# Query projection and convolution ahead of the keys' second half; suffix sums and output inside the inverse's steps

## The diff under test

`gdnq` (the delta rule's query projection) moves from behind `gdnv` to ahead of the third half of `gdnk`, and its convolution, SiLU and norms move ahead of the end of `gdnk`; its bank becomes 5. `gate_mem` and `q` change places. The four `z` pieces move from between the inverse's steps to between pieces of `sbv`, in bank 5. The suffix sums move behind `inv_G` and into two dense banks; `sb_out` becomes four steps, one a head, placed among `inv_V`, `inv_A` and `inv_Z`, and `mixers` comes free behind the last of them. Semaphores that stood for "the step before is done" are named anew to fit.

```diff
-        self.own_stage("gdnq", 4, KT, 0, whole=True)
+        self.own_stage("gdnq", 4, KT, 5, whole=True)
...
-        self.own_stage("z", 4, KT, 1, parts=2)
+        self.own_stage("z", 4, KT, 5, parts=2)
...
-        self.weave(["gdnk", "gdnv", "gdnq"], ["q", "gate_mem"], 2, 2)
+        self.weave(["gdnk", "gdnv"], ["gate_mem", "q"], 2, 2)
+        gdnq = self.pieces.pop(self.pieces_of("gdnq")[0])
+        self.pieces.insert(self.pieces_of("gate_mem")[0], gdnq)
...
     step("decay_sums")
+    dense_to("gdnq")
     step("spread_masks")
+    dense(3)
+    step("q_conv")
+    dense(3)
+    step("q_silu")
+    dense(3)
+    step("q_sums")
+    step("q_norms")
     dense_to("gdnk")
...
     step("gdn_bb")
-    dense_to("gdnq")
...
     step("block_parts")
-    fill("sbk", "sbk", "sbk")
-    step("q_conv")
-    fill("sbk")
-    step("q_silu")
-    fill("sbk", "sbk", "sbk")
+    fill("sbk", "sbk", "sbk", "sbk", "sbk")
     step("own_gram")
     fill("sbk", "sbk")
     step("solve_rows")
-    step("q_sums")
     fill("sbk", "sbk")
-    step("q_norms")
     step("mem_scores")
...
     step("conv_taps", H + 2)
-    fill("sbv", "sbv", "sbv")
-    step("sbk_sums")
-    fill("sbv")
+    fill("sbv", "sbv", "z")
     step("sbk_sums_T")
...
+    fill("sbv")
+    step("gdn_vT", 2)
+    fill("sbv")
+    step("gdn_vT", 3)
+    fill("sbv")
+    step("inv_G", 0)
+    fill("sbv")
+    step("inv_G", 1)
     step("sb_suffix")
-    fill("sbv", "sbv")
-    step("gdn_vT", 2)
-    fill("sbv", "sbv")
-    step("gdn_vT", 3)
-    step("inv_G", 0)
-    fill("z")
-    step("inv_G", 1)
-    step("sb_out")
     for t in SERIES:
         step("inv_R", t)
     for t in SERIES:
         step("inv_V", t)
-    fill("z")
+    step("sb_out", 0)
+    step("sb_out", 1)
     for t in SERIES:
         step("inv_A", t)
+    step("sb_out", 2)
     step("inv_Z", 1)
     step("inv_Z", 0)
-    fill("z", "z")
+    step("sb_out", 3)
     step("gdn_update", 0)
...
-        mixers_done = sum(st[0] == "dense" for st in TIMELINE[:TIMELINE.index(("sb_out",))]) + 1
+        mixers_done = sum(st[0] == "dense" for st in TIMELINE[:TIMELINE.index(("sb_out", H - 1))]) + 1
...
-                    pe.matmul(att_tiles[0], neg_tri, sb_sp[:, 0:2, :], start=True, stop=False)
+                    for j in range(2, TT):
+                        wait_emptied(pe, "sbv", j)
+                    pe.matmul(sum_tiles[0], neg_tri, sb_sp[:, 0:2, :], start=True, stop=False)
```

More of the change, by code:

```diff
@@ L44, in __init__ @@
         self.context_stage("gdnv", 512, H, 0)
-        self.own_stage("gdnq", 4, KT, 0, whole=True)
+        self.own_stage("gdnq", 4, KT, 5, whole=True)
         self.context_stage("sbk", 512, H, 0)
         self.context_stage("sbv", 512, TT, 0)
+        self.own_stage("gate_mem", 2, KT, 4)
         self.own_stage("q", 2, KT, 4)
-        self.own_stage("gate_mem", 2, KT, 4)
         self.own_stage("gate_sb", 2, KT, 5)
-        self.own_stage("z", 4, KT, 1, parts=2)
+        self.own_stage("z", 4, KT, 5, parts=2)
         self.own_stage("gate_gdn", 2, KT, 1, parts=2)
@@ L256, in make_timeline @@
     step("gdn_kT", 0)
+    fill("sbk", "gate_sb", "sbk")
+    step("mem_T")
     fill("sbk", "sbk")
-    step("mem_T")
-    fill("sbk")
+    step("mem_out")
+    fill("sbk", "gate_sb")
     step("conv_taps", H)
-    fill("gate_sb")
-    step("mem_out")
-    fill("sbv")
+    fill("gate_sb", "sbv")
+    step("sbk_sums")
     step("conv_taps", H + 2)
-    fill("sbv", "sbv", "sbv")
-    step("sbk_sums")
-    fill("sbv")
+    fill("sbv", "sbv", "z")
     step("sbk_sums_T")
@@ L272, in make_timeline @@
     step("silu", 1)
-    fill("sbv", "gate_sb")
+    fill("sbv", "z", "sbv")
     step("gdn_kT", 2)
     step("sb_scores")
-    fill("sbv")
+    fill("sbv", "z")
     step("sb_exps")
@@ L573, in hybrid_layer_core @@
         sb_z, sb_ex, sb_sp, sb_att, sb_after = key_tiles(0), key_tiles(2), key_tiles(4), key_tiles(6), key_tiles(8, TT - 1)
+        sum_tiles = [a[:, :].rearrange("p (b q) -> p b q", q=QW) for a in dense_banks[2:4]]
         att_tiles = [a[:, :].rearrange("p (b q) -> p b q", q=QW) for a in att]
@@ L710, in own_piece @@
                 if stage == "gdnq":
+                    pe.wait_ge(S["decay_made"], 1)
                     pe.wait_ge(S["own_scaled"], 1)
@@ L814, in _ @@
                     pe.wait_ge(S["q_made"], H + 2)
-                    pe.wait_ge(S["row_bank_1"], BLOCK // 4)
+                    pe.wait_ge(S["decay_made"], 3)
                     for h in range(H):
@@ L833, in _ @@
                     pe.wait_ge(S["q_scaled"], 1)
-                    pe.wait_ge(S["decay_made"], 3)
+                    pe.wait_ge(S["q_norms"], 1)
                     four(pah[1], heads_of(q_copy), None, transpose=True).then_inc(S["q_T_done"], 1)
@@ L848, in _ @@
                     pe.wait_ge(S["sb_after"], 1)
-                    pe.matmul(att_tiles[0], neg_tri, sb_sp[:, 0:2, :], start=True, stop=False)
[L850 to L853, removed]
-                elif what == "sb_out":
-                    pe.wait_ge(S["sb_att"], 2)
-                    for j in range(TT):
[L857 to L862, removed]
+                    for j in range(2, TT):
+                        wait_emptied(pe, "sbv", j)
@@ new lines, in _ @@
+                    pe.matmul(sum_tiles[0], neg_tri, sb_sp[:, 0:2, :], start=True, stop=False)
+                    pe.matmul(sum_tiles[0], neg_ones, sb_after[:, 0:2, :], start=False, stop=True).then_inc(S["sb_summed"], 1)
+                    pe.matmul(sum_tiles[1][:, 0, :], neg_tri, sb_sp[:, 2, :], start=True, stop=False)
+                    pe.matmul(sum_tiles[1][:, 0, :], neg_ones, sb_after[:, 2, :], start=False, stop=True)
+                    pe.matmul(sum_tiles[1][:, 1, :], neg_tri, sb_sp[:, 3, :], start=True, stop=True).then_inc(S["sb_summed"], 1)
+                elif what == "sb_out":
+                    h = i[0]
+                    if h == 0:
+                        pe.wait_ge(S["sb_att"], 2)
+                        for j in range(TT):
+                            wait_emptied(pe, "sbv", j)
+                    for j in range(TT):
+                        ins = pe.matmul(dense_banks[3][:, h * TOK:(h + 1) * TOK], sb_v[:, j, h * DH:(h + 1) * DH],
+                                        sb_att[:, j, h * TOK:(h + 1) * TOK], start=j == 0, stop=j == TT - 1)
+                    if h == H - 1:
+                        ins.then_inc(S["sb_oT"], 1)
@@ L863, in _ @@
                 elif what == "mem_scores":
                     pe.wait_ge(S["head_ready"], MT)
-                    pe.wait_ge(S["q_norms"], 1)
+                    pe.wait_ge(S["row_bank_1"], BLOCK // 4)
                     for h in range(H):
@@ L890, in _ @@
                 elif what == "gdn_gc":
-                    wait_emptied(pe, "gate_mem")
+                    wait_emptied(pe, "q")
                     pe.wait_ge(S["q_T_ready"], 2)
@@ L967, in _ @@
                     else:
-                        wait_emptied(pe, "gate_sb")
+                        wait_emptied(pe, "z")
                     for t in range(2 * k, 2 * k + 2):
@@ L980, in _ @@
                     pe.wait_ge(S["g_kd"], TT)
-                    pe.wait_ge(S["sb_arg"] if t < 2 else S["inv_G_ready"], 2 if t < 2 else t - 1)
+                    pe.wait_ge(S["sb_scaled"] if t < 2 else S["inv_G_ready"], 2 if t < 2 else t - 1)
                     if t == TT - 1:
@@ L1205, in _ @@
                     act.activation(q_tanh, q_y[:, :, :], ACT.Tanh, scale=0.5).then_inc(S["q_made"], 1)
-                elif what == "own_gram":
                     act.wait_ge(S["q_silu"], 1)
                     act.activation(q_sq, q_y[:, :, :], ACT.Square).then_inc(S["q_made"], 1)
+                elif what == "own_gram":
                     act.wait_ge(S["g_own_rows"], 1)
@@ L1243, in _ @@
                            .then_inc(S["sb_att"], 1)
-                elif what == "sb_out":
+                elif what == "sb_out" and i[0] == H - 1:
                     act.wait_ge(S["sb_oT"], 1)
@@ L1588, in _ @@
                         z = sb_z[:, 2 * n:2 * n + 2, :]
-                        dve.tensor_tensor(z, z, att_tiles[n], ALU.add).then_inc(S["sb_arg"], 1)
+                        dve.tensor_tensor(z, z, sum_tiles[n], ALU.add).then_inc(S["sb_arg"], 1)
                 elif what == "mem_scores":
```

## The program it belongs to

```python
h = rms_norm(x, norm1_g)                        # (512, 1024)
gdn_qkv, gdn_z, gdn_a, gdn_b, sb_qkv, mem_q, gate_logits = split(h @ w_in)
gdn_qkv = silu(causal_dwconv(gdn_qkv, conv_w))  # 4 taps; q, k, v of 4 heads x 128
gq, gk = l2norm(gq) * 128 ** -0.5, l2norm(gk)
o_gdn = gated_delta_rule_chunked(gq, gk, gv, g, beta)   # chunks of 64, (I + L)^-1 per chunk
o_gdn = rms_norm(o_gdn) * silu(gdn_z)           # z
# stick-breaking attention, per 128-query block
z = q @ k.T * scale
log_1mb = where(mask, log_sigmoid(-z), 0)
between = cumsum(log_1mb, reverse=True) - log_1mb       # suffix sums
att = where(mask, exp(log_sigmoid(z) + between), 0)
o_sb = att @ v                                  # output
o_mem = softmax(qm @ km.T * scale) @ vm
x = x + (g_gdn * o_gdn @ w_br_gdn + g_sb * o_sb @ w_br_sb + g_mem * o_mem @ w_br_mem) @ w_o
x = x + square(relu(rms_norm(x) @ w_up)) @ w_down
```

## Where the time went without the edit

| | before |
|---|---|
| three timed executions | 374.94, 364.54, 375.55 us |
| the profiled execution's own time | 364.54 us |
| its span, slowest core | 362.7 us |
| cores' spans | 357.4 to 362.7 us |
| PE / DVE / ACT busy | 321.7 / 165.6 / 113.5 us |
| moved by DMA | 82.87 MB |

### Profiler output for the unedited kernel

The page is one execution under the profiler, slowest core; times in us unless marked ns, Lnnn a source line. Parts: engine busy times, 40 slices in busy tenths (PEclk is TensorE's granted clock), DMA queues, the critical chain, the costliest instruction groups (busy, mean ns, idle before and its releaser), DMA issues.

```text
span 362.7 us, 4820 instructions; the slowest of 8 cores (357.4 to 362.7 us)
## 1 busy us (share of the span) xinstructions
PE 321.7 (89%) x1952; PEld 203.4 (56%) x1952; DVE 165.6 (46%) x380; ACT 113.5 (31%) x219; POOL 12.5 (3%) x11
## 2 busy tenths in 40 slices
PE   6599799999999789789999799999868999987774
PEld 6487557656686788676777578964423333322211
DVE  0677483139597508755986910366651110101000
ACT  1859637233322321326354753210010010101000
POOL 0000000100004003000000002000000000000000
PEclk9999999999999658899999999999998999999899
DMA  8999533798940018033366636489999999999993
GB/s 204 323 324 305 183 110 116 230 296 275 287 153 34 1 34 313 1 116 117 116 234 232 231 117 182 169 259 313 346 349 344 342 341 341 351 341 328 323 347 107
DMA packets 12582, 82.87 MB, mean 228 GB/s; under 512 B 1552, under 2 KB 1680, under 8 KB 3216
## 3 DMA queue, kind: packets, MB, share of 16 engines
q1 hardware_dynamic: 12560, 82.57, 68.7%
HBM read 82.30 MB, written 0.26 MB: 228 GB/s over the span
## 4 chain that ended last, share of the span: by engine, by line
PE 65%; DVE 12%; DMA 11%; ACT 8%; issue 2%; SPq 0%; DVEq 0%; ACTq 0%
PE dense L747 18%; DMA mixers<-in_stream 9%; PE dense L669 7%; PE dense L671 7%; PE dense L670 7%; PE mixer L747 5%; PE dense L716 4%; PE mixer L763 3%; DMA slab_G<-in_mem 2%; ACT w_hi L1102 2%; DVE w_lo L1422 2%; ACT mixers L1163 2%; PE mixer L959 1%; PE mixer L941 1%; PE mixer L785 1%
## 5 line engine op out<-in xcount | busy, mean ns | idle before, releaser
L1422 DVE SCALAR_TENSOR_TENSOR w_lo<-ring,small,w_hi 128x512 fp32r<-128x512 f32 x48 | 33.8, 747 | 46.4 <-ACT w_hi L1102 46.4
L669 PE MATMUL dense<-hT,w_hi 128*128 128x512 f32 x96 | 41.1, 428 | 2.2 <-ACTq L1131 1.4
L671 PE MATMUL dense<-hT,w_lo 128*128 128x512 f32 x96 | 38.6, 403 | 0.0
L670 PE MATMUL dense<-hT,w_hi 128*128 128x512 f32 x96 | 38.5, 401 | 0.0
L1102 ACT ACTIVATE w_hi<-ring,small 128x512 fp32r<-128x512 f32 x48 | 32.0, 721 | 2.3 <-PE dense L671 2.1
L669 PEld LDWEIGHTS dense<-hT,w_hi 128*128 128x128 f32 x96 | 18.8, 196 | 11.0 <-issue 7.4
L747 PE MATMUL mixer<-ring,h_own 128*64 128x512 f32 x96 | 22.3, 599 | 0.7 <-DVE small L1487 0.7
L670 PEld LDWEIGHTS dense<-hT,w_hi 128*128 128x128 f32 x96 | 18.9, 197 | 4.0 <-issue 0.5
L671 PEld LDWEIGHTS dense<-hT,w_lo 128*128 128x128 f32 x96 | 18.7, 194 | 4.3
L669 PE MATMUL dense<-w_hi,memT 128*128 128x512 f32 x32 | 13.3, 416 | 5.2 <-DVE w_lo L1422 5.2
L747 PE MATMUL dense<-late_ring,conv_kv 128*64 128x512 f32 x64 | 14.6, 597 | 2.2 <-DMA late_ring<-in_stream 2.2
(11 more groups left out here) (291 smaller groups left out, 503.8 us busy)
## 6 DMA issues: line engine op xcount, KB each, us to landing
ring<-in_stream SPq DMA_DIRECT2D x38, 1024.0 KB, 7.7
late_ring<-in_stream SPq DMA_DIRECT2D x18, 1024.0 KB, 28.8
mixers<-in_stream SPq DMA_DIRECT2D x11, 1024.0 KB, 24.4
slab_G<-in_stream SPq DMA_DIRECT2D x6, 1024.0 KB, 28.1
slab_G<-in_x SPq DMA_DIRECT2D x4, 512.0 KB, 14.0
ring<-in_stream SPq DMA_DIRECT2D x3, 512.0 KB, 9.0
slab_G<-in_mem SPq DMA_DIRECT2D x2, 512.0 KB, 6.6
const<-in_consts SPq DMA_DIRECT2D x1, 584.0 KB, 19.4
```

The costliest lines, as they stand in the source:

```text
L669: pe.matmul(dst, lhs[0], rhs[0], start=first, stop=False)
L670: pe.matmul(dst, lhs[0], rhs[1], start=False, stop=False)
L671: return pe.matmul(dst, lhs[1], rhs[0], start=False, stop=last)
L1422: ins = dve.scalar_tensor_tensor(out=low[:, c], in0=raw[:, c], scalar=gain_of(h["stage"])[:, h["k0"] + k:h["k0"] + k + 1], in1=high[:, c]. ...
```

## Measured

Change in run time: +1.2%.

| | before | changed |
|---|---|---|
| median of all executions | 374.56 us (13) | 378.56 us (12) |
| shortest | 364.54 us | 368.57 us |
| profiled execution, its span | 364.54, 362.7 us | 370.35, 368.5 us |
| PE / DVE / ACT busy | 321.7 / 165.6 / 113.5 us | 323.2 / 166.0 / 113.8 us |

The ratio is 1.0123 (95% interval 1.0065 to 1.0181): the changed kernel is 0.7 to 1.8% slower. The medians hold executions in which one die or both ran at a lower clock, whatever the kernel; the ratio leaves them out and rests on two executions of the kernel before (364.54 and 366.02 us) and four of the changed one (368.57 to 370.35 us).

A forecast was written before the change was run, and what follows sets the result against it. TensorE, nearly always busy, bounds the kernel up to the last inverse step, then the weight stream at about 340 GB/s. Terms: -11 (TensorE's path) + 1 (stream) + 2 (waits) = -8 us from 364.54, about 357 us, range 350 to 367.

The forecast's parts named there:

- The projection at full clock: Query projection, moved between the keys' halves where the clock was full: about 7.4 us instead of 13.20.
- Everything behind shifts by that: All work behind the moved projection, VectorE's chain too, comes earlier; first `sbk` product near 127 instead of 135: 8 us.
- the wait one step earlier: TensorE's wait for the query's VectorE work: claimed to go, 1.89 us.
- 2 us of waits: Between the inverse's parts, shorter steps may leave TensorE 2 us of waits for VectorE and ScalarE.
- The later release: All eight loads wait for the last output head, until 242.3, 8.0 later; with fewer blocks and a closed gap, 1 us lost.
- two blocks fewer: z's two blocks are gone before the late loads, so less is left to load: 6.1 us at 3.06 each.
- a closed gap: The gap between the five loads at 234.72 and the three at 239.90 closes: 1 us.
- The gains of 8, 1.89 and 2 us: On TensorE's path: earlier `sbk` start, query's VectorE wait gone, perhaps 2 us of slow clock behind it; total given 11.
- from 234.72 to 242.3 us: Start of the late loads today and with the change, after the inverse, copy and two z pieces; given as 8.0 later.
- the forecast's own terms: Late loads' start: 242.3 behind the last output head, 11 us gained on TensorE's path, 2 us of waits in the inverse.
- the forecast 8 us: Whole kernel: net gain of 8 us from the profiled execution's 364.54, to about 357.

## Review

### Why the prediction was wrong

The change was forecast to take the kernel from 364.54 to 357 us. It made it 1.23% slower (0.65 to 1.81%): about 370 us where the kernel before takes 365. Most mechanisms in the forecast were there. But TensorE lost, in two waits that the forecast did not look for, more than the change gave.

- **The projection at full clock: right.** It was forecast at 13.2 x 0.56 = 7.4 us in its new place and took 7.34. The granted clock was 0.56 behind a wait in the old place and 1.00 in the new one, where the engine had been busy. The Trainium skill (TensorE: Matmul & The Clock Gate, "What's actually happening") says that the array's clock is throttled by default and that activity releases it; the trace agrees.
- **"Everything behind shifts by that", the step that failed.** The forecast let all that follows the projection's new place move by the projection's 7.4 us, so that the first product of the next keys (`sbk`) would start near 127 us. It came at 140.14 on the slowest core (135.10 before). Blocks come through a ring of four slots, in one queue. The moved projection is one piece: it gives back its two blocks only with its last product. The other two slots held the second key block and the first `gate_mem` block. So the queue waited 15.8 us for that product and moved 2 GB/s from 60 to 70 us, and loads went out again at 70.92. TensorE waited 5.24 us for the second `gate_mem` block and later 1.92 us for a `q` block; the eight products behind each took 3.68 and 3.44 us instead of 1.94, at a granted clock of 0.82 to 0.86 in these stretches. These waits and slow products are 10.4 of the 13.1 us by which the `sbk` product came late; on core 1, with 3.0 us of such waits, it came at 133.29. In the old order TensorE waited for no block, though the projection stopped the queue there too, for 27.8 us: what TensorE needed next had been loaded. The forecast priced the projection's time on TensorE, and not the blocks that TensorE needs right behind it while the loader is held.
- **A second wait, from an edit passed over.** The change also puts two key pieces less ahead of the own rows' step. TensorE comes to the solver's 32 products sooner than VectorE's chain allows, waits there 3.3 us on the slowest core and 4.2 us on another, and runs them in 5.55 instead of 3.99 us. The forecast took off 1.89 us for the wait one step earlier, which did go, and had nothing for this one. With those two pieces put back the changed kernel took 365.27 us against 364.68, ratio 1.0018 (1.0006 to 1.0031): the loss fell from 4.5 to 0.7 us, by 3.8, give or take 2.
- **"2 us of waits" between the inverse's steps: did not come.** From 223 to 246 us, which is the inverse, TensorE of the slowest core was busy without a gap.
- **The later release: right.** It was forecast that eight loads behind the last output head start later but that two blocks fewer (6.1 us) and a closed gap (1 us) give 7.1 us back. From the first of these loads to the end it was 128.0 us before and is 121.0 now, on the slowest cores: 7.0 us.
- **Two slips in the sums, under 1 us each.** The gains of 8, 1.89 and 2 us make 11.9 and not 11, and from 234.72 to 242.3 us it is 7.6 and not 8.0. Both lie on the careful side and explain nothing of the miss.

The main cause is thus that TensorE lost, in two new waits, what the projection's move gave, and the wait for blocks is the larger. The changed kernel with both taken away (two pieces put back, the blocks of `q` and `gate_mem` loaded to a quarter) took 359.47 us against 364.68, ratio 0.9854 (0.9833 to 0.9875): 9.8 us by the ratios below the changed kernel, 3.8 of them from the pieces and 6.0 from the short loads. The short loads alone do nothing for the kernel before (368.24 against 367.29 us, one execution each), so it is the wait for blocks that they take away, not traffic in general. The first loads behind the last output head then start at 236.07 us on the slowest core, where the forecast's own terms give 242.3 - 11 + 2 = 233.3; some 3 of the forecast 8 us are not found even so, and a wait for blocks of 2 us is still there.

Taken apart, the kernel before with the query's part of the change alone took 366.12 us, and with the other part alone (z, suffix sums, output by heads, two key pieces fewer) 376.00, against 367.29, one execution each. The two figures do not add up to the whole. I take it that the missing key pieces cost more while the query's convolution is still behind them (3.65 us of wait on core 1, 1.89 before); the other part with these pieces put back was not tried. In that kernel the end came only 4.5 us sooner behind the late loads, not 7, and why is open. A projection that gives back its first block halfway, or another place for it with real full loads, was not tried.

### What to carry to other kernels

A piece that is moved takes its buffers along. Before pricing a move in a kernel with a loader ring, write down which blocks fill the slots while the piece runs and when each is given back: a piece that gives back half the ring only at its end stopped the loader here for 15.8 us, though it ran for 7.3, and the engine paid at the next block, not at the piece. What it pays hangs on what it needs next: in the old place the stop of 27.8 us cost no wait for a block. And read every regrouped line of a long schedule: how many pieces stand ahead of each step that waits for another engine is a quantity of its own, and two pieces fewer cost about 4 us here.

### What the hardware showed that was not expected

The same two loads at the same point cost the cores differently. In the changed kernel's profiled execution the waits for blocks of the four-slot ring came to 3.0 to 3.8 us on cores 1, 3, 4 and 7 and 6.1 to 7.2 us on cores 0, 2, 5 and 6, one of each neighbouring pair; spans were 360.3 to 361.4 us and 365.6 to 368.5 us. The block loaded first behind the projection took 7.03 us to land on core 2; on core 1 it took 4.76. The metric takes the slower group, so a wait for DMA that looks like 3 us on one core counts as 7. The Trainium skill (HBM Reference, "Specifications (TRN2)") says that the two cores of a pair share their memory's bandwidth, about 358 GB/s each when both stream; the 336 to 347 GB/s in most slices of the tail lie just under it. That the sharing makes the difference within a pair is my reading; no run here isolates it.
